# Prompt attention in a one-core decoder step: group 0 by runs of 128 consecutive tokens, groups 1 and 2 by residue, joined through 0/1 matrix products

## What was changed

Group 0 is now computed for 128 consecutive queries (a segment) against the keys of that segment and of the one before it, 256 keys, or 128 for the first segment. Groups 1 and 2 stay with one residue in each step, and their queries and keys are written in residue order by ScalarE when it copies the projection out of PSUM (three instructions where there was one). Each step now keeps two maxima, two sums and two results that are not yet divided, one for group 0 and one for groups 1 and 2 together. Once a head's four steps are done, two products with 0/1 matrices bring the maxima and sums of each order into the other one, VectorE works out the two weights and scales the eight results, and eight 128-column products with the identity write both kinds, added, into one PSUM bank in token order; one VectorE instruction gates the head. The final transpose of each step is gone. The matrices are loaded into the buffers of `causal` and `ones`, which are loaded after the attention.

```diff
--- before.py
+++ after.py
-    lag = 4 * i[:, None] + 3 - np.arange(MASK0)[None, :]
-    prompt[:, :MASK0] = np.where((lag >= 0) & (lag <= 128), 0, neg)
     dist = i[:, None] - i[None, :]
-    prompt[:, MASK0:MASK0 + P] = np.where(dist >= 0, 0, neg)
-    prompt[:, MASK0 + P:] = np.where((dist >= 0) & (dist % 4 == 0), 0, neg)
+    prompt = np.zeros((P, 3 * P), np.float32)
+    prompt[:, 0:P] = np.where(dist <= 0, 0, neg)
+    prompt[:, P:2 * P] = np.where(dist >= 0, 0, neg)
+    prompt[:, 2 * P:] = np.where((dist >= 0) & (dist % 4 == 0), 0, neg)
     b, t = np.arange(SAMP) // NT, np.arange(SAMP) % NT
     dec = np.zeros((2, NT, 3, 12), np.float32)
     for g, (_, d) in enumerate(GROUPS):
...
     dec = np.repeat(dec.reshape(2, 1, -1), P // 2, axis=1).reshape(P, -1)
+    to_token = (i[:, None] % 32 == i[None, :] // 4).astype(np.float32)
+    four = np.arange(4)
+    kept = np.concatenate([i[:, None] % 4 == four, i[:, None] // 32 == four], axis=1).astype(np.float32)
     causal = (i[:, None] <= i[None, :]).astype(np.float32)
     block = ((b[:, None] == b[None, :]) & (t[:, None] <= t[None, :])).astype(np.float32)
...
+BY_CLASS = [kind in "qk" and g > 0 for kind, g, _ in UNITS]
...
-        stat = small[:, 32:36]
+        neg_max = small[:, 32:34]
...
+        def stats(h):
+
+            return lse[:, 32 * (h % 2):32 * (h % 2) + 32].rearrange("p (w a z s) -> p w a z s", w=2, a=2, z=2)
+
+        top = lse[:, 64:72].rearrange("p (a s) -> p a s", a=2)
+        share = lse[:, 72:88].rearrange("p (w a s) -> p w a s", w=2, a=2)
+        parts = lse[:, 88:104].rearrange("p (w a s) -> p w a s", w=2, a=2)
+        total = lse[:, 104:112].rearrange("p (a s) -> p a s", a=2)
+        weight = lse[:, 112:120].rearrange("p (a s) -> p a s", a=2)
+        turned = ps_s[:, 512:1024]
+        to_token, to_class = causal[:, :], ones[:, :]
+        kept = side[:, 18404:18412].rearrange("p (a x) -> p a x", a=2)
+        spread = lse[:, 64:128]
+
...
+
+        def head_of(half, offset):
+
+            j = half - ATT0 - 3 * PACE - offset
+            return j // (4 * PACE) if 0 <= j < 4 * H * PACE and j % (4 * PACE) == 0 else None
 
...
-                nc.scalar.activation(ev[0:cols, c, :].rearrange("p (a n) -> p a n", a=2), banks, func).then_inc(evac, 1)
+                if BY_CLASS[u]:
+                    rows = ev[:, c, 0:SEQ].rearrange("p (r i) -> p r i", r=4)
+                    for part, (i0, i1) in enumerate(((0, HALF // 4), (HALF // 4, P))):
+                        nc.scalar.activation(rows[:, :, i0:i1], acc[c][:, part, 0:4 * (i1 - i0)].rearrange("p (i r) -> p r i", r=4), ACT.Copy)
+                    nc.scalar.activation(ev[:, c, SEQ:TOK], acc[c][:, 1, SEQ - HALF:HALF], ACT.Copy).then_inc(evac, 1)
+                else:
+                    nc.scalar.activation(ev[0:cols, c, :].rearrange("p (a n) -> p a n", a=2), banks, func).then_inc(evac, 1)
                 if STORED[u]:
                     act_e.wait_ge(evac, EVACS[u])
                     t = SEQ if kind in "qk" else TOK
...
             def attention(half):
 
+                if (h := head_of(half, 4)) is not None:
+                    act_e.wait_ge(ls_v, 11 * h + 6)
+                    nc.scalar.activation(share, share, ACT.Exp, scale=SCALE).then_inc(at_e, 1)
                 if at := step_of(half, 0):
-                    n = 4 * at[0] + at[1]
-                    act_e.wait_ge(at_x, n + 1)
-                    nc.scalar.activation(prow, prow, ACT.Exp, bias=stat[:, 1:2], scale=SCALE, accum_out=stat[:, 2:3]).then_inc(at_e, 1)
+                    h, r = at
+                    act_e.wait_ge(at_m, 5 * (4 * h + r) + 5)
+                    for a in range(2):
+                        cols = slice(P if a == 0 and r == 0 else 256 * a, 256 * (a + 1))
+                        mm = nc.scalar.activation(prow[:, cols], prow[:, cols], ACT.Exp, bias=neg_max[:, a:a + 1], scale=SCALE,
+                                                  accum_out=stats(h)[:, 0, a, 1, r:r + 1])
+                    mm.then_inc(at_e, 1)
                 if at := step_of(half, 2):
-                    n = 4 * at[0] + at[1]
+                    h, r = at
+                    n = 4 * h + r
                     act_e.wait_ge(at_pt, n + 1)
-                    if n:
-                        act_e.wait_ge(at_o, n)
-                    nc.scalar.activation(pT, ps_s[:, 0:768].rearrange("p (x q) -> p x q", x=6), ACT.Copy).then_inc(at_pc, 1)
-                j = half - ATT0 - 3
-                if j >= 4 * PACE and j % (4 * PACE) == 0 and j <= 4 * PACE * H:
-                    h = j // (4 * PACE) - 1
-                    act_e.wait_ge(at_g, 4 * h + 4)
...
-                if at := step_of(half, 6):
-                    n = 4 * at[0] + at[1]
-                    pe.wait_ge(at_on, n + 1)
-                    nc.tensor.transpose(ps_w[:, 2 * P:3 * P], oN, ident[:, :]).then_inc(at_ot, 1)
+                if (h := head_of(half, 4)) is not None:
+                    if h == 0:
+                        pe.wait_ge(const_in, 96)
+                    pe.wait_ge(ls_v, 11 * h + 2)
+                    nc.tensor.matmul(turned[:, 0:32], to_token, spread[:, 32:64], start=True, stop=True)
+                    nc.tensor.matmul(turned[:, 32:64], to_class, spread[:, 0:32], start=True, stop=True).then_inc(at_t, 1)
+                if (h := head_of(half, 8)) is not None:
+                    pe.wait_ge(ls_v, 11 * h + 11)
+                    for s in range(4):
+                        nc.tensor.matmul(turned[:, s * P:(s + 1) * P], oU[:, s, 0, :], ident[:, :], start=(s == 0), stop=False)
+                    for r in range(4):
+                        mm = nc.tensor.matmul(turned[:, r:SEQ:4], oU[:, r, 1, :], ident[:, :], start=False, stop=(r == 3))
+                    mm.then_inc(at_t, 1)
                 if at := step_of(half, 0):
                     h, r = at
                     n = 4 * h + r
+                    cls, first = slice(r * P, (r + 1) * P), max(0, r - 1) * P
                     if r == 0:
                         pe.wait_ge(qk_in, 16 * h + 16)
-                    if n:
-                        pe.wait_ge(at_pc, n)
-                    nc.tensor.matmul(ps_s[:, 0:512], qk[:, 0, r:SEQ:4], qk[:, 3, :], start=True, stop=True)
-                    nc.tensor.matmul(ps_s[:, 512:640], qk[:, 1, r:SEQ:4], qk[:, 4, r:SEQ:4], start=True, stop=True)
-                    nc.tensor.matmul(ps_s[:, 640:768], qk[:, 2, r:SEQ:4], qk[:, 5, r:SEQ:4], start=True,
+                    after(pe, at_c, 2 * n - 1)
+                    nc.tensor.matmul(ps_s[:, 2 * P - (r + 1) * P + first:2 * P], qk[:, 0, cls], qk[:, 3, first:(r + 1) * P], start=True, stop=True)
+                    nc.tensor.matmul(ps_s[:, 2 * P:3 * P], qk[:, 1, cls], qk[:, 4, cls], start=True, stop=True)
+                    nc.tensor.matmul(ps_s[:, 3 * P:4 * P], qk[:, 2, cls], qk[:, 5, cls], start=True,
                                      stop=True).then_inc(at_sc, 1)
                 if at := step_of(half, 2):
-                    n = 4 * at[0] + at[1]
-                    pe.wait_ge(at_e, n + 1)
-                    for y in range(6):
+                    h, r = at
+                    pe.wait_ge(at_e, 5 * h + r + 1)
+                    for y in range(0 if r else 1, 4):
                         mm = nc.tensor.transpose(ps_s[:, y * P:(y + 1) * P], prow[:, y * P:(y + 1) * P], ident[:, :])
                     mm.then_inc(at_pt, 1)
                 if at := step_of(half, 4):
                     h, r = at
                     n = 4 * h + r
-                    pe.wait_ge(at_pc, n + 1)
-                    if n:
-                        pe.wait_ge(at_g, n)
+                    pe.wait_ge(at_c, 2 * n + 1)
                     if r == 0:
                         pe.wait_ge(va_in, 48 * h + 48)
-                    nc.tensor.matmul(ps_w[:, P:2 * P], pT[:, 4, :], vP[:, 4 + r, :], start=True, stop=False)
-                    for x in range(4):
-                        nc.tensor.matmul(ps_w[:, P:2 * P], pT[:, x, :], vP[:, x, :], start=False, stop=False)
-                    nc.tensor.matmul(ps_w[:, P:2 * P], pT[:, 5, :], vP[:, 8 + r, :], start=False, stop=True).then_inc(at_o, 1)
+                    else:
+                        nc.tensor.matmul(ps_w[:, 0:P], pT[:, 0, :], vP[:, r - 1, :], start=True, stop=False)
+                    nc.tensor.matmul(ps_w[:, 0:P], pT[:, 1, :], vP[:, r, :], start=(r == 0), stop=True)
+                    nc.tensor.matmul(ps_w[:, P:2 * P], pT[:, 2, :], vP[:, 4 + r, :], start=True, stop=False)
+                    nc.tensor.matmul(ps_w[:, P:2 * P], pT[:, 3, :], vP[:, 8 + r, :], start=False, stop=True).then_inc(at_o, 1)
...
+                if (h := head_of(half, 2)) is not None:
+                    if h == 0:
+                        dve.wait_ge(const_in, 96)
+                    own = stats(h)[:, 0]
+                    dve.wait_ge(at_e, 5 * h + 4)
+                    for a in range(2):
```

(139 more changed lines are left out.)

3 lines of the change are left out of this document (1 added, 2 removed).

## What the kernel has to compute

```python
def _masked_softmax_lse(scores, mask):
    s = jnp.where(mask, scores, -jnp.inf)
    m = jnp.max(s, axis=-1, keepdims=True)
    e = jnp.exp(s - m)
    z = jnp.sum(e, axis=-1, keepdims=True)
    return e / z, (m + jnp.log(z))[..., 0]

# position t of a group reads t - j*dilation, j = 0..window//dilation
...
scores = jnp.einsum('bdnqhe,bdnkhe->bdnhqk', qs, kb, ...) * ATT_SCALE
...
wts = jax.nn.softmax(jnp.stack(lses, axis=0), axis=0)
o_a = jnp.sum(wts[..., None] * jnp.stack(outs, axis=0), axis=0)
o_a = o_a.reshape(bsz, l, A_WIDTH).astype(x.dtype) * jax.nn.silu(z_a)
```

## The kernel as it stood

| | before |
|---|---|
| median of 3 runs | 3016.37 us (3013.75 to 3020.86) |
| the profiled execution | 3018.53 us, span 3016.8 us |
| granted TensorE clock (mean) | 0.998 |
| PE busy | 2963.3 us, 98% of the span |
| DVE busy | 1863.4 us, 62% |
| ACT busy | 871.2 us, 29% |
| POOL busy | 1214.0 us, 40% |
| chain that ended last, by engine | PE 93%, DMA 4%, DVE 2% |
| its three largest lines | L1388 25%, L1390 24%, L1389 24% |

### Profiler output for the unedited kernel

One profiled execution on the slowest core, in us unless ns is written; L12 is line 12 of the kernel. 1 busy time (PEld: TensorE's weight loads), 2 busy tenths in 40 slices (PEclk: granted clock), 3 DMA queues, 4 the chain that ended last, 5 costly groups with the idle time before them and its releaser, 6 DMA issues.

```text
span 3016.8 us, 51654 instructions
## 1 busy us (share of the span) xinstructions
PE 2963.3 (98%) x22252; PEld 2818.2 (93%) x22252; DVE 1863.4 (62%) x2018; ACT 871.2 (29%) x1241; POOL 1214.0 (40%) x576
## 2 busy tenths in 40 slices
PE   5999999999999999999999999999999999999998
PEld 4898899999999999999999999999999989999886
DVE  3304788988785787878887756766667665211302
ACT  3111122233233232233222242333323343211312
POOL 1143344434333334344344544444444434444332
PEclk9999999999999999999999999999999999999999
DMA  9879776554346776646667666656566666876643
GB/s 350 337 271 353 308 270 242 202 204 148 128 152 208 275 280 233 207 184 243 249 231 262 249 219 215 235 198 240 204 209 232 225 205 213 299 254 246 252 174 139
DMA packets 220457, 704.81 MB, mean 234 GB/s; under 512 B 26739, under 2 KB 129899, under 8 KB 170795
## 3 DMA queue, kind: packets, MB, share of 16 engines
q1 hardware_dynamic: 157686, 471.33, 44.8%
q0 software_dynamic: 5248, 174.60, 14.4%
q10 hardware_dynamic: 57296, 55.59, 5.5%
HBM read 630.85 MB, written 245.17 MB: 290 GB/s over the span
## 4 chain that ended last, share of the span: by engine, by line
PE 93%; DMA 4%; DVE 2%; issue 0%; SPq 0%; ACT 0%; POOL 0%; DVEq 0%; ACTq 0%; POOLq 0%
PE acc L1388 25%; PE acc L1390 24%; PE acc L1389 24%; DMA side<-in_keys_t 2%; PE ps_s L1542 1%; PE ps_s L1427 1%; PE ps_w L1447 1%; PE ps_s L1257 1%; DMA w_raw<-in_w_ada_t 1%; DVE side L1800 1%; PE ps_s L1508 1%; PE ps_t L1402 1%; PE ps_s L1435 1%; PE ps_s L1627 1%; PE ps_s L1626 1%; PE ps_s L1628 1%
## 5 line engine op out<-in xcount | busy, mean ns | idle before, releaser
L895 POOL TENSOR_TENSOR w_lo<-w_raw,w_hi 128x1024 fp32r<-128x1024 f32 (+1 forms) x416 | 1075.5, 2604 | 1755.2 <-ACT w_hi L954 1755.2
L1388 PE MATMUL acc<-act,w_hi 128*128 128x288 f32 x5744 | 1717.1, 299 | 2.4 <-POOL w_lo L895 2.3
L1390 PE MATMUL acc<-act,w_lo 128*128 128x288 f32 x5744 | 1692.1, 295 | 0.0
L1389 PE MATMUL acc<-act,w_hi 128*128 128x288 f32 x5744 | 1691.8, 295 | 0.0
L1388 PEld LDWEIGHTS acc<-act,w_hi 128*128 128x128 f32 x5744 | 1078.3, 188 | 36.9 <-issue 28.7
L1389 PEld LDWEIGHTS acc<-act,w_hi 128*128 128x128 f32 x5744 | 1078.6, 188 | 1.1
L1390 PEld LDWEIGHTS acc<-act,w_lo 128*128 128x128 f32 x5744 | 1077.8, 188 | 0.0
L954 ACT ACTIVATE w_hi<-w_raw 128x1024 fp32r<-128x1024 f32 (+1 forms) x418 | 403.9, 1015 | 479.4 <-PE acc L1390 192.5
L1829 DVE TENSOR_TENSOR side<-side 128x2048 f32<-128x2048 f32 x96 | 280.6, 2923 | 98.5 <-DMA side<-in_vals_t 85.7
L1022 ACT ACTIVATE ev<-acc 128x576 f32<-128x576 f32 x144 | 93.7, 651 | 804.5 <-PE acc L1390 801.3
L1800 DVE TENSOR_TENSOR side<-side 128x2048 f32<-128x2048 f32 x96 | 276.0, 2875 | 77.2 <-DMA side<-in_keys_t 74.2
(11 more groups left out here) (334 smaller groups left out, 2755.4 us busy)
## 6 DMA issues: line engine op xcount, KB each, us to landing
w_raw<-in_w_in_t SPq DMA_DIRECT2D x160, 1024.0 KB, 7.5
out_s_kv<-in_cache_a_w POOLq DMA_DIRECT2D x80, 1632.0 KB, 9.1
side<-in_keys_t SPq DMA_DIRECT2D x52, 1024.0 KB, 7.8
side<-in_vals_t SPq DMA_DIRECT2D x52, 1024.0 KB, 8.0
out_s_kv<-in_cache_a_w POOLq DMA_DIRECT2D x24, 1344.0 KB, 8.1
w_raw<-in_w_ada_t SPq DMA_DIRECT2D x24, 1024.0 KB, 8.2
w_raw<-in_w_gate_t SPq DMA_DIRECT2D x16, 1024.0 KB, 9.9
w_raw<-in_w_o_b_t SPq DMA_DIRECT2D x16, 1024.0 KB, 7.3
```

The costliest lines, as they stand in the source:

```text
L895: nc.gpsimd.tensor_tensor(dst, raw[:, SLOT[s], ks, 0:cols], wh[:, u % 2, ks, 0:cols].bitcast(F32), ALU.subtract).then_inc(lo, 1)
L1388: nc.tensor.matmul(out, wh[:, c, k, 0:cols], high, start=(k == 0), stop=False)
L1389: nc.tensor.matmul(out, wh[:, c, k, 0:cols], low, start=False, stop=False)
L1390: mm = nc.tensor.matmul(out, wl[:, c, k, 0:cols], high, start=False, stop=(k == kt - 1))
```

## A guess before measuring

TensorE was taken to bound the kernel, busy for all of a 480 us stretch of prompt attention. Its work there falls from 123 us to 79 us, 44 us less; with 2 us taken off, the forecast is 2974 us, range 2964 to 2990.

## Measured

New time over old: 0.9879, so faster.

The changed kernel takes 2983.09 us (median of 4 runs, 2976.53 to 2984.94), beside 3018.61 us of the kernel before on the same chips. The ratio is 0.9879 with a 95% interval of 0.9857 to 0.9902, so it is faster by 36.5 us (3018.61 x 0.0121), with an interval of 29.6 to 43.2 us. That is less than the 42 us that were forecast, and 2983.09 us lies inside the stated range. It is 9 us above the 2974 us that were forecast: 2 us of these are the kernel before, whose median went from 3016.37 to 3018.61 us with one more run, and the rest is gain that was not found.

What follows compares the result with a forecast made beforehand.

Steps and rivals of the forecast that it cites:

- TensorE bounds that stretch, and its time adds one for one: Prompt attention: TensorE is busy for all of a 480 us stretch, so TensorE time taken from the stream counts.
- The sum of the new TensorE work: 62 us for the steps and 17 us for the join: Prompt attention: 1.94 us a step, 62 us in all, plus 2.1 us a head, 17 us; 79 us against 123 us.
- 2 us taken off, for first scores at 0.25 us a block of 128 columns: Score products: 2 us off the gain if first scores cost 0.25 us a block, as the 512-column one did.
- The contiguous operands priced at the value products' spacing: Score products: 128-column products took 0.45 us with strided operands; now contiguous, every block is priced at 0.21 us.
- VectorE has less to do in a step: Attention steps: VectorE's work in a step falls, so it should not take the gain back; no size given.
- ScalarE's longer copies stand off the path: ScalarE's copies get longer but stand off the path, so they should not take the gain back; no size given.
- VectorE and ScalarE should not take the gain back: Prompt attention: neither engine should take back the TensorE gain of 44 us, less 2 us.
- the rival: Each head's end: small VectorE steps make TensorE wait 9 us a head, adding 72 us, about 3046 us; slower: 0.03.

## Afterwards

### Why the prediction was right, and where it missed

The main cause of the 36.5 us is the TensorE time that the prompt attention takes out of the stream of projection matmuls. From 480 to 1530 us, the stretch that holds it, the breaks of that stream add up to 153.2 us before and to 114.4 us after. That is 38.8 us less, against 36.5 us by the ratio of the times. In five other kernels, with parts of the change undone, cut or done alone, the gain by the ratio follows the gain in that time within 1.6 us.

**TensorE bounds that stretch, and its time adds one for one.** Right. When the eight products with the identity at each head's end were replaced by four transposes (1.34 us a head less), the kernel took 2969.16 us, 14 us less by the ratios, where 10.7 us of products were taken from TensorE and the breaks of the stream shrank by 12.2 us.

**The sum of the new TensorE work: 62 us for the steps and 17 us for the join.** Right. A step costs 1.69 us for scores and values and 0.35 us for the transposes (less in the first step of a head, 1.94 us on average), 62 us over 32 steps; the join costs 2.14 us a head, 17 us. The 0.21 us that was priced for a 128-column product measured 0.22 us. Before, the same instructions took 122 to 123 us, so 43 us are gone, where 44 us were forecast.

**2 us taken off, for first scores at 0.25 us a block of 128 columns.** This term was not found. The changed kernel's 256-column score product takes 0.43 us, 0.22 us a block; the 0.25 us of before belong to a product whose queries were read with a stride. The forecast of 42 us came nearer to the measured 36.5 us by it, and that is luck.

**Where the 43 us come from.** Cutting group 0 to 256 keys in the old kernel, and nothing else, gave 35.6 us (34 us by the spacings). Putting groups 1 and 2 back to token order in the new one cost 10.5 us by the ratios and 0.48 us a step, 15 us, by the spacings. The missing final transpose (0.11 us a step), the contiguous queries of group 0 (0.57 us against 0.43 us for a 256-column product) and the shorter first step of each head are some 12 us by the spacings, argued from them and not run alone; the join gives 17 us back.

**The contiguous operands priced at the value products' spacing.** Right in size; no mechanism was named. With only the queries of groups 1 and 2 read with a stride, a step took 0.38 us more, with only the keys 0.46 us more, and with both 0.48 us more: each of the two alone costs most of it. The Trainium skill, in "SBUF — State Buffer", section "Door 1: The DMA port swizzle", says that an access which crosses to a new line of 16 bytes pays a penalty; a stride of four 32-bit values does that at each element, and the trace agrees (0.22 us against 0.36 to 0.47 us). No run tries a stride of two or three, so that the line is the reason is not shown. The same place says that any non-contiguous access pattern in PSUM slows matmuls significantly. The trace disagrees: four products that write every fourth column of the PSUM bank take 0.89 us (681.35 to 682.24), as long as the four before them that write contiguous columns (680.46 to 681.35). The measurement decides, for products that start 0.22 us apart; no run has faster ones.

**"VectorE has less to do in a step".** This step failed. The VectorE instructions of the prompt attention sum to 99 us before and to 121 us after, the work at each head's end with them. The work was cut where columns fell away, but some 34 us of the 121 are what short instructions lasted beyond their usual 0.17 us, up to 2.4 us each; without these it would have been 87 us. They were prolonged where they met a subtraction on GpSimd, as told at the end. The source view of VectorE shows it for the scaling of the maximum, with duration as minimum, median and maximum in ns: the one column of before, then the two columns of after.

```profile
L1932 DVE TENSOR_SCALAR small<-small x32: 153/154/156, 545.1 to 1473.0; 128x1 f32<-128x1 f32 x32
```

```profile
L2022 DVE TENSOR_SCALAR small<-lse x32: 168/333/2305, 549.0 to 1437.8; 128x2 f32<-128x2 f32 x32
```

This had no visible price at the end, since VectorE still had idle time in the stretch (392 of 480 us busy).

**"ScalarE's longer copies stand off the path".** Right, but for one wait of 0.5 us, in which a transpose of the stream's finished output stood behind a copy on ScalarE. ScalarE was busy for 881.5 us instead of 871.2 us. With one copy in place of the three, and the operands strided again, the breaks of the stream grew by 15.9 us beside the changed kernel's without its two waits, and the strided products alone account for 15.4 us of that, so no more than that wait can be put down to the three copies.

**VectorE and ScalarE should not take the gain back; the rival was a chain of small VectorE steps at each head's end that makes TensorE wait 9 us a head.** Nearly right: the rival's 72 us did not come, but in eight heads the chain held TensorE up once. The timelines of PE, DVE and ACT around it:

```profile
1359.81 0.29 PE L1434 MATMUL acc<-act,w_lo 128*128 128x288 f32 x1
1363.65 0.90 PE L1488 MATMUL ps_s<-ident_sb,side 128*128 128x128 f32 x3 [3.54 <-ACT side L1077]
```

```profile
1355.78 2.29 DVE L1883 TENSOR_TENSOR side<-side 128x2048 f32<-128x2048 f32 x1 [8.34 <-DMA side<-in_vals_t]
...
1361.02 0.17 DVE L1991 TENSOR_TENSOR lse<-lse 128x16 f32<-128x16 f32 x1
```

```profile
1361.23 0.22 ACT L1071 ACTIVATE lse<-lse 128x16 f32<-128x16 f32 x1 [11.39 <-DVE lse L1991]
```

Read it from the last row back: ScalarE waited 11.39 us for the join's small steps, which stood behind a VectorE instruction that had waited 8.34 us for a load of cached values, and the next exponentials and the transposes on TensorE came late by 3.5 us. None of the four other kernels that have this chain shows a gap of that size; the longest at these transposes are 0.1 to 1.4 us. The late start itself is no exception. In this head VectorE began its part (1360.31) 15.1 us after TensorE's first product with a 0/1 matrix (1345.22). In the same head of the four others it was 11.6 to 11.7 us, and in two more heads of each trace 8 to 9 us. So a delay of 12 us is all but hidden, at most 0.5 us of TensorE's time in those four traces, and one of 15 us is not. The 43 us less this gap and a short wait give the 38.8 us of the stretch. How often the changed kernel goes past 12 us stays open, with one trace of it; the measured 36.5 us (29.6 to 43.2 us) leaves room for either.

### What to carry to other kernels

Where one engine is full for a whole stretch, price each of its instructions by the distance between the starts of neighbours, before and after: that sum said 44 us and 43 us were found, while busy times and durations of overlapping matmuls say neither. Before an operand is read with a stride in every step, see whether the copy that writes it anyway can write it in order. And when small instructions move to an engine that shares its work with long ones, expect that some wait behind a long one, and ask how far ahead of its reader each stands: here a delay of 12 us was hidden and one of 15 us was not.

### What the runs showed of the hardware that was not expected

- A stride of four 32-bit values in either operand of a 128x128x128 product takes its spacing from 0.22 us to 0.36 to 0.47 us; with both operands strided it is 0.44 to 0.47 us outside a head's first step, so the two costs overlap rather than add. The strided weight loads lasted 307 to 334 ns, the contiguous ones 187 to 192 ns.
- A stride of four in what a 128x128x128 product writes to PSUM cost nothing at 0.22 us a product: 0.89 us for four either way.
- A VectorE `tensor_scalar` over two columns lasted up to 2.3 us, and was prolonged in all 16 of the 32 cases in which it started while GpSimd's 128x1024 subtraction ran, and in none of the 16 others. In each of the 16 it ended 0.02 to 0.03 us after the GpSimd instruction did. The one-column form of before stayed at 153 to 155 ns in all 19 of its overlaps. The timelines of the two engines in one case; the first row of GpSimd is its first instruction alone, the second row both:

```profile
654.10 2.40 POOL L921 TENSOR_TENSOR w_lo<-w_raw,w_hi 128x1024 fp32r<-128x1024 f32 x1 [7.46 <-ACT w_hi L980]
654.10 6.87 POOL L921 TENSOR_TENSOR w_lo<-w_raw,w_hi 128x1024 fp32r<-128x1024 f32 x2 [7.46 <-ACT w_hi L980]
```

```profile
654.24 2.28 DVE L2022 TENSOR_SCALAR small<-lse 128x2 f32<-128x2 f32 x1
```

  By the Trainium skill, "SBUF — State Buffer", section "Who interferes with whom", a `tensor_scalar` in a two-port mode and a GpSimd instruction hold one pair of ports in turn, each for its whole length, and the trace agrees for the two-column form (654.24 + 2.28 = 656.52 us, just after 654.10 + 2.40 = 656.50 us). That the one-column form stays out of that mode is argued from its 19 overlaps alone.
- The prologue's end moved between 128.5 and 134.1 us over seven profiled executions, which is 16% of the change's whole gain; a single trace's span can't tell a difference of that size.
